# MLP up product with all four column tiles of a k tile in one run: four 512-column products, then four of 256 columns

## The diff under test

The pairs (0, 1) and (2, 3) of column tiles become one run of four. For each k tile, TensorE now takes four 512-column products with `whi`, for the four banks in turn, and then four 256-column products with `wlo`, before it goes on to the next k tile. Before, it went through both k tiles of a unit with the first pair of banks and then through both with the second pair. The wait on `norm2_squares`, which in the first unit of the first chunk stood ahead of the second pair, now stands ahead of the first product.

```diff
                     pe.wait_ge(lo_done, u + 1)
-                    for two in ((0, 1), (2, 3)):
-                        if first_x and first and two[0]:
+                    for two in ((0, 1, 2, 3),):
+                        if first_x and first:
                             pe.wait_ge(sem("norm2_squares"), 1)
                         for k in range(s.kt):
                             kt, end = uu * s.kt + k, last and k == s.kt - 1
```

## What the kernel has to compute

```python
D_MODEL, SEQ = 2048, 256
# x: 256 x 2048, w1: 2048 x 8192, w2: 8192 x 2048
h = jnp.square(jax.nn.relu(rms_norm(x, norm2_w) @ mlp_w1))   # up, squared ReLU
x = x + h @ mlp_w2                                           # down
```

## Baseline

| | |
|---|---|
| time, median of 3 runs | 2091.86 us (2091.68 to 2092.92) |
| profiled execution: time, span | 2091.93 us, 2090.1 us |
| TensorE (PE) busy | 2077.9 us, 99% |
| weight loads (PEld) busy | 1772.6 us, 85% |
| VectorE (DVE), ScalarE (ACT) busy | 1222.9 us (59%), 1060.8 us (51%) |
| share of PE in the chain that ended last | 99% |
| granted TensorE clock, mean | 0.999 of full speed |
| products with `whi` in the up stage (L985) | 1024, 128 x 512 columns each |
| products with `wlo` in the up stage (L988) | 1024, 128 x 256 columns each |

### Profiler output for the unedited kernel

One profiled execution on the slowest core, in us unless ns is written; L12 is line 12 of the kernel. 1 busy time (PEld: TensorE's weight loads), 2 busy tenths in 40 slices (PEclk: granted clock), 3 DMA queues, 4 the chain that ended last, 5 costly groups with the idle time before them and its releaser, 6 DMA issues.

```text
span 2090.1 us, 26745 instructions
## 1 busy us (share of the span) xinstructions
PE 2077.9 (99%) x10708; PEld 1772.6 (85%) x10708; DVE 1222.9 (59%) x1487; ACT 1060.8 (51%) x1446; POOL 6.1 (0%) x12
## 2 busy tenths in 40 slices
PE   9999999999999999999999999999999999999998
PEld 7888888888898888888889988888888888888886
DVE  5555556556567667546555557555545655655655
ACT  6343566645566566545564345554434434434443
POOL 0000000000000000000000000000000000000000
PEclk9999999999999999999999999999999999999999
DMA  7666554665556544565645446566666666656664
GB/s 251 183 187 187 167 159 145 194 189 185 184 162 189 165 150 142 176 197 176 195 150 153 140 133 210 182 190 187 193 195 186 192 196 189 188 193 188 192 192 149
DMA packets 211099, 375.15 MB, mean 179 GB/s; under 512 B 13843, under 2 KB 48885, under 8 KB 210582
## 3 DMA queue, kind: packets, MB, share of 16 engines
q1 hardware_dynamic: 210982, 373.52, 58.5%
HBM read 371.38 MB, written 2.10 MB: 179 GB/s over the span
## 4 chain that ended last, share of the span: by engine, by line
PE 99%; ACT 0%; DMA 0%; SPq 0%; DVE 0%; issue 0%; ACTq 0%
PE acc L496 22%; PE acc L498 22%; PE acc L497 22%; PE acc L985 6%; PE xb L985 3%; PE tp L985 3%; PE acc L988 3%; PE tp L508 2%; PE acc L878 2%; PE acc L879 2%; PE acc L880 2%; PE tp L988 1%; PE xb L988 1%; PE acc L699 1%; PE xb L727 1%; PE acc L702 0%
## 5 line engine op out<-in xcount | busy, mean ns | idle before, releaser
L1537 DVE TENSOR_TENSOR wlo<-raw,whi 128x1024 fp32r<-128x1024 f32 (+1 forms) x650 | 789.9, 1218 | 708.7 <-ACT whi L1042 708.0
L1042 ACT ACTIVATE whi<-raw 128x1024 fp32r<-128x1024 f32 (+1 forms) x650 | 684.1, 1054 | 797.1 <-PE acc L498 559.9
L496 PE MATMUL acc<-whi,ahi 128*128 128x512 f32 (+1 forms) x1488 | 581.3, 391 | 0.0
L498 PE MATMUL acc<-whi,alo 128*128 128x512 f32 (+1 forms) x1488 | 574.3, 386 | 0.0
L497 PE MATMUL acc<-wlo,ahi 128*128 128x512 f32 (+1 forms) x1488 | 573.4, 385 | 0.0
L498 PEld LDWEIGHTS acc<-whi,alo 128*128 128x128 f32 x1488 | 279.3, 188 | 56.8
L496 PEld LDWEIGHTS acc<-whi,ahi 128*128 128x128 f32 x1488 | 279.6, 188 | 55.6 <-issue 2.7
L497 PEld LDWEIGHTS acc<-wlo,ahi 128*128 128x128 f32 x1488 | 279.8, 188 | 53.2
L985 PE MATMUL acc<-bT,whi 128*128 128x512 f32 x512 | 160.8, 395 | 0.0
L496 PE MATMUL acc<-whi,bhi 128*128 128x512 f32 x384 | 150.5, 392 | 0.0
L498 PE MATMUL acc<-whi,blo 128*128 128x512 f32 x384 | 149.5, 389 | 0.0
(11 more groups left out here) (336 smaller groups left out, 2286.8 us busy)
## 6 DMA issues: line engine op xcount, KB each, us to landing
raw<-in_mlp_w SPq DMA_DIRECT2D x256, 512.0 KB, 4.3
raw<-in_w_in_a SPq DMA_DIRECT2D x128, 512.0 KB, 3.8
raw<-in_w_ple_gate SPq DMA_DIRECT2D x64, 512.0 KB, 4.1
raw<-in_w_in SPq DMA_DIRECT2D x64, 512.0 KB, 3.9
raw<-in_w_in_b SPq DMA_DIRECT2D x40, 512.0 KB, 4.0
raw<-in_w_out_a SPq DMA_DIRECT2D x32, 512.0 KB, 4.3
raw<-in_w_out_b SPq DMA_DIRECT2D x32, 512.0 KB, 4.3
raw<-in_w_out SPq DMA_DIRECT2D x32, 512.0 KB, 4.4
```

The source lines that it names most:

```text
L496: pe.matmul(o, hi[:, kt, tok], whi[:, slot, wc], start=start, stop=False)
L498: mm = pe.matmul(o, lo[:, kt, tok], whi[:, slot, wc], start=False, stop=stop)
L1042: act.activation(whi[:, u % RING, 0:n], raw[:, u % RING, 0:n], ACT.Copy).then_inc(hi_done, 1)
L1537: dve.tensor_tensor(wlo[:, u % RING, 0:n], raw[:, u % RING, 0:n], whi[:, u % RING, 0:n].bitcast(F32), ALU.subtract).then_inc(lo_done, 1)
```

## Expected

The prediction took TensorE, busy 2077.9 of 2090.1 us, to bound the kernel. Fewer turns gain 1.0 us and the moved wait loses about 0.9 us: net -0.1 us, given as 2091.6 us, range 2089.6 to 2093.4.

## On the chip

Change in run time: +0.20%.

The kernel with the change took 2095.03 us (median of 20 runs, 2092.3 to 2096.39), the kernel before beside it 2090.64 us (median of 20, 2088.16 to 2092.92). The ratio is 1.0020, 95% interval 1.0014 to 1.0026: slower by some 4 us. The time lies above the forecast range.

What follows compares the result with a forecast made beforehand.

Steps and rivals of the forecast that it cites:

- TensorE alone sets the end: Whole kernel: TensorE is busy 2077.9 of 2090.1 us, holds 99% of the chain of waits, waits for nothing inside the up stage.
- the wait on the squares, moved ahead of the first product: Start of the first up stage: the first product waits for ScalarE's one-column copy, ending at 1377.42 us; about 0.9 us lost, once.
- half the turns between long and short products: Up stages: 256 groups of eight have one turn each way instead of two; 256 x 4 ns = 1.0 us gained.
- the 4 ns: Up stages: four products took 696 ns against an estimated 692 ns without turns; some 4 ns were assigned to the turns.
- later evacuation of banks 0 and 1: Up stages: both banks are freed some 0.7 us later per chunk; counted as nothing, weights being split about four units ahead.
- The estimate of 118.6 ns for a 256-column product: Up stages: short product's price, from a line through 512 columns at 227.5 ns and 272 columns at 125.4 ns.
- The strongest way to the other side: Up stages: four short products outrun weight loads, losing 7 ns each; with the wait about 8 us, 2100 us; slower had 0.06.
- The evidence set against it: Transposes elsewhere: eight of 128 columns, each with its own load, took 0.87 us, 109 ns each, so loads can follow closer.
- The odds: Whole kernel's time: faster 0.07, within 0.2% 0.87, slower 0.06.

## Afterwards

### Why the prediction was wrong

The main cause of the slowdown is the length of the runs: when the four 512-column and four 256-column products of a k tile are each taken in one run of four instead of two runs of two, eight products take 1403.3 ns instead of 1393.3, and 256 such groups make 2.56 us. Two mixtures show it, though not why the length matters. With the new loop order but runs of two, eight products took 1393.3 ns and the kernel 1.0003 times its time before (0.9994 to 1.0012); with the old loop order, the wait in its old place and runs of four, 1403.3 ns and 1.0014 times (1.0005 to 1.0023). The second cause is the moved wait, by which the first up product started 1.02 us late, once. The two make some 3.6 us; the medians moved by 4.4, with an interval from 2.9 to 5.4.

- **That TensorE alone sets the end: right.** It was busy for 2080.8 of 2093.5 us, its list of waits has one new row, of 0.9 us, and what else was found is in how closely products follow each other.
- **That the wait on the squares, moved ahead of the first product, would cost 0.9 us: right.** In the traced execution TensorE sat idle for 0.87 us there, until ScalarE's one-column copy had ended, and by the starts the product came 1.02 us late. With the wait after four products, 0.26 us were lost.
- **That half the turns between long and short products would give back 1.0 us: wrong, and this is the step that failed.** The prediction took the 4 ns by which a group of four exceeded a straight line through other stages for a price of turning, and halved the number of turns. The excess is no fixed price per turn. Steady runs, measured in place, cost 226.7 ns for a long and 120.0 ns for a short product, 1387 ns for eight; above that, runs of one cost 27 ns, of two 7, of four 17 and of eight 10. The kernel before was at the cheapest of the four lengths tried, so its small excess was no sum that fewer turns could return. The term came out as 2.56 us lost instead of 1.0 us gained.
- **That later evacuation of banks 0 and 1 would count for nothing: right.** No wait of TensorE on it appears, though the delay is larger than the 0.7 us stated: the last product of bank 0 began 1.51 us ahead of the chunk's last before the change and 0.35 us after it, 1.2 us later.
- **The estimate of 118.6 ns for a 256-column product, from a straight line through other stages, was off where it was used:** 115.2 ns before the change, 120.0 in a steady run. That it equals the pace after the change, 118.6, is chance. The line was drawn through runs of equal products (512 columns in the down stage, 272 elsewhere) and couldn't tell what a product costs in a mixture: a long product took 226.7 ns among its like and 233 among short ones.
- **The strongest way to the other side, that four short products in a row would outrun their weight loads and cost 8 us, had the sign right, but neither its size nor its reason was borne out.** Short products lost 3.4 ns each by their starts, not 7, while long ones gained 0.9. With 64 instead of 128 weight columns in the short products, runs of four fell to 1387 ns, but runs of two rose to 1407 ns; a plain shortage of loads would have made both faster. The evidence set against it was poor too: the transposes that followed each other at 109 ns have a shorter load, 140 ns, than these products with 188. Loads of the transposes and of the short products in the kernel before (duration in ns: min, median, max):

```profile
L508 PEld LDWEIGHTS tp<-tab,x x192: 138/140/231, 5.5 to 1388.3; 128*128 128x128 f32 x192
L988 PEld LDWEIGHTS acc<-bT,wlo x512: 187/188/188, 1376.8 to 1995.0; 128*128 128x128 f32 x171
```

- **The odds, 0.87 for a time within 0.2%, rested on the sum alone.** Its prices came from stages that hold one width, and 1024 short and 1024 long products turn an error of 5 ns in each pair into 5 us, more than the 4.2 us of the bound. The clock had no part: 0.999 of full speed was granted in both profiled executions.
- **Two slips of little weight.** From 2091.86 us, 0.1 us less is 2091.8, not 2091.6. And the base was the median of three runs; that of twenty is 2090.64, so the kernel moved by 4.4 us where the sum had it move by -0.1.

What makes two the cheapest run length, and why the length matters at all, isn't settled. Loop order and banks are ruled out by the two mixtures as the cause of the 10 ns, and a fixed price per turn by the four lengths. A plain shortage of loads doesn't fit the 64-column products; but there the load and the product changed together, and no run changed the load alone.

### What to carry to other kernels

Where TensorE is the whole chain and products of different widths are mixed, the order of the widths is worth a measurement of its own: here it moved eight products between 1393 and 1413 ns with not an instruction more or less. Read the price of a product from the very mixture, not from a line through stages that hold one width, and don't divide an excess by the number of turns without a second order to test it. What a wait costs when it is moved ahead of the first product can be estimated beforehand from a timeline of the engine that signals: here 0.9 us of lag were read, and the product started 1.0 us late.

### What the runs showed of the hardware

- A long product's spacing depends on what else is in the stream: 226.7 ns in a run of its like, 233 ns on average where two or four short ones alternate with two or four long ones, even between two other long products. Behind a run of eight short ones the first five long products came 228 to 236 ns apart, the next three 226.7.
- The spacing of a mixture isn't monotonic in the run length (1413, 1393, 1403, 1397 ns per eight for 1, 2, 4, 8), and with 64 weight columns in the short products the order of run lengths turns round (1387, 1407, 1387 for 1, 2, 4).
- In a steady run of 256-column products the pace depends on the number of weight columns: 120.0 ns with 128, whose load lasts 188 ns, and 113.4 ns with 64, whose load lasts 134 ns. Load and product change together here, so that it is the load that sets the pace isn't shown. A load of 64 columns, from the run that tried runs of one and two with them (duration in ns: min, median, max):

```profile
L996 PEld LDWEIGHTS acc<-bT,wlo x360: 133/134/138, 1553.8 to 1967.7; 128*64 128x64 f32 x180
```

  The Trainium skill, page "TensorE: Matmul & The Clock Gate", section "Back-to-back issue gap", says that in a stream of loads and products both set the spacing. The steady short runs (113.4 against 120.0 ns) fit with that; the order of the mixtures doesn't follow from it.
